# A transformer layer with 32 experts: the first half of the last weight place moved from x's buffer to that of x's transposes, the experts' operands into x's buffer, a shorter choice of experts, x's additions later

### What does this kernel compute?

```python
hz = rmsnorm(x, norm_moe[l]).reshape(T, D_MODEL)
g_logits = hz @ w_router_group[l] + b_router_group[l]          # 4 groups
g_prob, g_idx = lax.top_k(softmax(g_logits), 1)
e_in = the 8 expert logits of the chosen group
w_top, e_idx = lax.top_k(softmax(e_in), 2)                     # 2 experts of that group
gates = g_prob * (w_top / sum(w_top))
...
for e in range(32):
    he = silu(hz @ w_exp_gate[l, e]) * (hz @ w_exp_up[l, e])   # 1024 -> 512
    y = y + comb[:, e:e + 1] * (he @ w_exp_down[l, e])         # 512 -> 1024
x = x + y
return rmsnorm(x, norm_final)
```

### What was edited?

The arena grows by 256 columns. `hT`, the transposes of x, now lies right before the attention's projections and thus is the first half of the last place; it is free when the logits of tile 1 are finished. SyncE orders this half then (`filled(sp, "logit1")`) and no longer after the additions of x. What the experts keep moves into x's buffer (`gu`, `O`, `O_last`, one gain), and `xe` is split in two halves elsewhere. The additions of x (`begin_y`) are put later: one between the gather and gate and up, two behind the second half of the gather. The counts' maximum is taken later, the final norm's gains come in one load ahead of that half in place of five later ones, the choice of experts has one operation less and one that is shorter by its scaled constants, and one operation instead of two fills a tile of `Pg`.

```diff
--- before.py
+++ after.py
@@ -198,17 +198,17 @@
 
 
         ring = [sb(f"ring{i}", [P, 8, 512]) for i in range(RING)]
-        arena = sb("arena", [P, 28300])
+        arena = sb("arena", [P, 28556])
         used = [0]
 
         def take(n):
             used[0] += n
-            assert used[0] <= 28300, used
+            assert used[0] <= 28556, used
             return arena[:, used[0] - n:used[0]]
 
+        xe_f = take(256)
         xn_f = take(2048)
         xn = xn_f.rearrange("p (t d) -> p t d", t=NT)
-        hT = take(2048).rearrange("p (k t) -> p k t", k=KD)
         yT_f = take(4096)
         y_f, T_f = yT_f[:, 0:2048], yT_f[:, 2048:4096]
         hvo_f = take(4096)
@@ -226,7 +226,9 @@
         DB1 = DB + 1
         vb = cv_f[:, 0:NT * HB * DB1].rearrange("p (t h d) -> p t h d", t=NT, h=HB)
         Cs = cv_f[:, NT * HB * DB1:NT * HB * DB1 + HB * DB1]
-        x_sb = take(2048).rearrange("p (t d) -> p t d", t=NT)
+        x_f = take(2048)
+        x_sb = x_f.rearrange("p (t d) -> p t d", t=NT)
+        hT = take(2048).rearrange("p (k t) -> p k t", k=KD)
         qkv_f = take(2048)
         qaT = qkv_f[:, 0:1024].rearrange("p (c t) -> p c t", c=4)
         kaT = qkv_f[:, 1024:1280]
@@ -379,13 +381,12 @@
                   flat(ring[2]), flat(ring[3]), last_place]
         assert len(places) == N_PLACES
 
-        gain_f = [cst[:, K_TRIU:K_TRIU + 512], last_place[:, 2048:2560]]
-        hT_f = hT.rearrange("p k t -> p (k t)")
-        xe, gu = hT_f[:, 0:512].rearrange("p (k s) -> p k s", k=KD), hT_f[:, 512:1024]
-
-        O = hT_f[:, 1024:1536]
-        O_last = hT_f[:, 1536:2048]
-
+        xe_halves = [f.rearrange("p (k s) -> p k s", k=KD // 2) for f in (cst[:, K_TRIU:K_TRIU + 256], xe_f)]
+        gu = x_f[:, 0:512]
+
+        O, O_last = x_f[:, 512:1024], x_f[:, 1024:1536]
+
+        gain_f = [x_f[:, 1536:2048], last_place[:, 2048:2560]]
 
         posm = cv_f[:, 0:2 * NE].rearrange("p (t n) -> p t n", t=NT)
         comb = cv_f[:, 68:132].rearrange("p (t n) -> p t n", t=NT)
@@ -407,8 +408,8 @@
             at[0] += 2 * n
             return cv_f[:, at[0] - 2 * n:at[0]].rearrange("p (t n) -> p t n", t=NT)
 
-        lg, gq, ohg, el, above, key, share, sel, top, top_key = (
-            r3(36), r3(4), r3(4), r3(32), r3(32), r3(32), r3(32), r3(32), r3(8), r3(8))
+        lg, gq, ohg, el, key, share, sel, top, top_key = (
+            r3(36), r3(4), r3(4), r3(32), r3(32), r3(32), r3(32), r3(8), r3(8))
         gmax, gsum, mr, rr, g1, minus_gmax, minus_e1 = (r3(1) for _ in range(7))
         e1, e2 = top[:, :, 0:1], top[:, :, 1:2]
         cmaxf = cv_f[:, at[0]:at[0] + 1]
@@ -439,7 +440,6 @@
 
         s_logit_e, s_route, s_route_e, s_M, s_cnt = sem("s_logit_e"), sem("s_route"), sem("s_route_e"), sem("s_M"), sem("s_cnt")
         s_pos = sem("s_pos")
-        s_begun = sem("s_begun")
         s_last_down, s_last_o, s_left_y, s_right_y = sem("s_last_down"), sem("s_last_o"), sem("s_left_y"), sem("s_right_y")
         s_last_left = sem("s_last_left")
         s_gained, s_outn_act, s_gain_pe, s_gain_sb = sem("s_gained"), sem("s_outn_act"), sem("s_gain_pe"), sem("s_gain_sb")
@@ -548,8 +548,9 @@
             load(sp, 6)
             filled(sp, "F15P3")
             load_half(sp, N_PLACES - 1, 1)
-            sp.wait_ge(s_begun, 1)
-            sp.wait_ge(s_x2n, 2)
+            sp.dma_start(gain_rows, norm_final.rearrange("(r c) -> r c", c=P)).then_inc(s_gain, 16)
+
+            filled(sp, "logit1")
             load_half(sp, N_PLACES - 1, 0)
             sp.wait_ge(s_gu_quarter, 1)
             for i in BY_QUARTERS:
@@ -560,14 +561,7 @@
             for i in BY_QUARTERS:
                 wait_release(sp, i, 1)
                 load_half(sp, i, 1)
-            for i in range(N_PLACES + 4, LATE_HALVES[0][0] - 1):
-                wait_release(sp, i, 1)
-                load(sp, i)
-            gains_ = norm_final.rearrange("(r c) -> r c", c=P)
-            for lo, n, cols in ((0, 8, slice(0, 64)), (0, 4, slice(64, 128)), (4, 2, slice(64, 128)), (6, 1, slice(64, 128)),
-                                (7, 1, slice(64, 128))):
-                sp.dma_start(gain_rows[lo:lo + n, cols], gains_[lo:lo + n, cols]).then_inc(s_gain, 16)
-            for i in range(LATE_HALVES[0][0] - 1, LATE_HALVES[0][0]):
+            for i in range(N_PLACES + 4, LATE_HALVES[0][0]):
                 wait_release(sp, i, 1)
                 load(sp, i)
             for group in LATE_HALVES:
@@ -738,7 +732,7 @@
                 for k in range(4 * half, 4 * half + 4):
                     for j in range(4):
                         e = j // 2
-                        mm = nc.tensor.matmul(bank[6][32 * j:32 * j + 32, :], xe[:, k, SLOTS * e:SLOTS * (e + 1)],
+                        mm = nc.tensor.matmul(bank[6][32 * j:32 * j + 32, :], xe_halves[k // 4][:, k % 4, SLOTS * e:SLOTS * (e + 1)],
                                               w[j][:, (k % 4) * 512:(k % 4 + 1) * 512], start=(k == 0), stop=(k == KD - 1))
                     if k == 1 and quarter_read is not None:
                         mm.then_inc(quarter_read, 1)
@@ -811,23 +805,22 @@
             begin_y(0, 0)
             b = open_job("pos1")
             nc.tensor.matmul(b[:, 0:32], ones, sel[:, 0, :], start=True, stop=False)
-            begin_y(0, 1)
             pe.wait_ge(s_M, 2)
             close_job("pos1", nc.tensor.matmul(b[:, 0:32], strict, sel[:, 1, :], start=False, stop=True))
-            begin_y(1, 0)
             pe.wait_ge(s_pg, 1)
             pe.wait_ge(s_x2n, 2)
             for k in range(4):
                 mm = gather_one(k, 1, first=False)
             mm.then_inc(s_gat_half, 1)
-            begin_y(1, 1).then_inc(s_begun, 1)
+            begin_y(0, 1)
             gate_up_first(0)
             gather_half(1).then_inc(s_gat, 1)
+            begin_y(1, 0)
+            begin_y(1, 1)
+            gate_up_second(0)
             b = open_job("cnt")
             nc.tensor.matmul(b[:, 0:32], ones, sel[:, 0, :], start=True, stop=False)
             close_job("cnt", nc.tensor.matmul(b[:, 0:32], ones, sel[:, 1, :], start=False, stop=True))
-            gate_up_second(0)
-            taken(pe, "cnt", "dve")
             for G in range(LAST):
                 if G == 2:
 
@@ -837,6 +830,8 @@
                     gate_up(G)
                 reached(pe, s_o, G)
                 gather(G + 1)
+                if G == 0:
+                    taken(pe, "cnt", "dve")
                 turn(G)
                 pe.wait_ge(s_sg, G + 1)
                 turn_select(bank[6]).then_inc(s_stt, 1)
@@ -857,7 +852,7 @@
                     w = [arrived(pe, NUMBER[G, e, 2], f2) for e in range(2)]
                     down_half(f2, w).then_inc(read, 1)
                 if G == LAST - 2:
-                    pe.wait_ge(s_gain, 80)
+                    pe.wait_ge(s_gain, 16)
                     spread_gain(0)
                     pe.wait_ge(s_gain_sb, 1)
             pe.wait_ge(s_st, LAST + 1)
@@ -958,18 +953,17 @@
                 settle()
                 did(V.tensor_reduce(mr[:, t, :], ohg[:, t, :], AX_X, ALU.max))
                 settle()
-                did(V.tensor_scalar(ohg[:, t, :], ohg[:, t, :], mr[:, t, :], 1.0, ALU.is_equal, ALU.subtract))
-                settle()
-                did(V.scalar_tensor_tensor(c3(el[:, t, :], 4), over(ohg[:, t, :], EG), -NEG, c3(lg[:, t, 4:36], 4),
-                                           ALU.mult, ALU.add))
+                did(V.scalar_tensor_tensor(c3(el[:, t, :], 4), over(ohg[:, t, :], EG), mr[:, t, :], c3(lg[:, t, 4:36], 4),
+                                           ALU.subtract, ALU.add))
                 settle()
                 did(V.max(out=top[:, t, :], in_=el[:, t, :]))
                 settle()
 
-                did(V.tensor_scalar(above[:, t, :], el[:, t, :], e2[:, t, :], 2.0 * NE, ALU.is_gt, ALU.mult))
+
                 did(V.scalar_tensor_tensor(key[:, t, :], el[:, t, :], e2[:, t, :], ranks_e, ALU.is_equal, ALU.mult))
                 settle()
-                tt(key[:, t, :], key[:, t, :], above[:, t, :], ALU.add)
+                did(V.scalar_tensor_tensor(key[:, t, :], el[:, t, :], e2[:, t, :], key[:, t, :], ALU.is_gt, ALU.add))
+                settle()
                 did(V.max(out=top_key[:, t, :], in_=key[:, t, :]))
                 settle()
                 did(V.tensor_scalar(sel[:, t, :], key[:, t, :], top_key[:, t, 1:2], None, ALU.is_ge), s_M)
@@ -981,10 +975,8 @@
                 return slice(2 * pair + e, 2 * pair + e + 1) if isinstance(pair, int) else bass.ds(2 * pair + e, 1)
 
             def select_tile(pair, t):
-                for e in range(2):
-                    ins = V.tensor_scalar(Pg[:, t, SLOTS * e:SLOTS * (e + 1)], slots[:, 0:SLOTS], posm[:, t, place_of(pair, e)],
-                                          None, ALU.is_equal)
-                return ins
+                both = slice(2 * pair, 2 * pair + 2) if isinstance(pair, int) else bass.ds(2 * pair, 2)
```

(8 more changed lines are left out.)

### What did one profiled run look like?

One profiled execution on the slowest core, in us unless ns is written; L12 is line 12 of the kernel. 1 busy time (PEld: TensorE's weight loads), 2 busy tenths in 40 slices (PEclk: granted clock), 3 DMA queues, 4 the chain that ended last, 5 costly groups with the idle time before them and its releaser, 6 DMA issues.

```text
span 707.3 us, 8982 instructions
## 1 busy us (share of the span) xinstructions
PE 558.4 (79%) x3759; PEld 346.9 (49%) x3759; DVE 221.8 (31%) x537; ACT 82.1 (12%) x186; POOL 8.0 (1%) x19
## 2 busy tenths in 40 slices
PE   6999999999999999994764937649376493766973
PEld 5875558888998885441322403224032240323422
DVE  2367447858646563220202202022020210202101
ACT  2122213101012031000000000000000000000012
POOL 0000000000000000000000000000000000000000
PEclk9999999999999999997968979688796887968898
DMA  8998252420854898999999999999999999999993
GB/s 296 386 383 224 71 176 69 150 86 1 336 221 160 353 381 317 429 426 430 427 424 429 427 428 427 427 428 425 429 426 427 427 428 429 427 428 421 422 406 142
DMA packets 39805, 239.61 MB, mean 339 GB/s; under 512 B 4839, under 2 KB 7252, under 8 KB 26836
## 3 DMA queue, kind: packets, MB, share of 16 engines
q1 hardware_dynamic: 38332, 237.51, 82.5%
q10 hardware_dynamic: 1432, 1.51, 1.0%
HBM read 237.76 MB, written 1.25 MB: 338 GB/s over the span
## 4 chain that ended last, share of the span: by engine, by line
PE 57%; DMA 36%; SPq 3%; DVE 2%; issue 1%; ACT 0%; POOL 0%; DVEq 0%; ACTq 0%; POOLq 0%
DMA arena<-in_w_exp_up_dram 22%; DMA ring<-in_w_exp_up_dram 11%; PE bank L741 11%; PE bank L1612 9%; PE bank L1382 8%; PE bank L722 5%; PE bank L800 4%; PE bank L1396 4%; PE bank L1608 4%; SPq L504 3%; PE bank L1370 2%; PE bank L1456 2%; PE bank L779 2%; DMA arena<-in_w_exp_down_dram 2%; PE bank L1665 1%; PE bank L1645 1%
## 5 line engine op out<-in xcount | busy, mean ns | idle before, releaser
L741 PE MATMUL bank<-ring,arena 128*32 128x512 f32 x608 | 138.1, 692 | 62.6 <-DMA arena<-in_w_exp_up_dram 41.9
L741 PE MATMUL bank<-arena 128*32 128x512 f32 x416 | 121.2, 710 | 58.5 <-DMA ring<-in_w_exp_up_dram 44.4
L1061 DVE TENSOR_TENSOR arena<-bank,arena 128x256 f32<-128x256 f32 x32 | 13.6, 425 | 328.9 <-PE bank L722 328.9
L741 PEld LDWEIGHTS bank<-ring,arena 128*32 128x32 f32 x608 | 34.2, 125 | 107.7 <-issue 107.7
L741 PEld LDWEIGHTS bank<-arena 128*32 128x32 f32 x416 | 29.5, 128 | 111.5 <-issue 109.1
L722 PEld LDWEIGHTS bank<-arena 128*128 128x128 f32 x512 | 58.5, 192 | 14.1 <-issue 13.4
L722 PE MATMUL bank<-arena 128*128 128x64 f32 x512 | 61.0, 277 | 0.0
L1382 PE MATMUL bank<-arena,ring 128*128 128x256 f32 x256 | 56.5, 379 | 0.0
L1382 PEld LDWEIGHTS bank<-arena,ring 128*128 128x128 f32 x256 | 48.2, 190 | 7.4 <-issue 1.1
L1612 PE MATMUL bank<-ring,arena 128*128 128x256 f32 x192 | 42.9, 380 | 0.2 <-DVE arena L2014 0.2
L800 PE MATMUL bank<-arena 128*32 128x512 f32 x256 | 40.2, 595 | 0.0
(11 more groups left out here) (228 smaller groups left out, 535.5 us busy)
## 6 DMA issues: line engine op xcount, KB each, us to landing
ring<-in_w_exp_up_dram SPq DMA_DIRECT2D x17, 2048.0 KB, 39.2
ring<-in_w_exp_gate_dram SPq DMA_DIRECT2D x15, 2048.0 KB, 34.9
arena<-in_w_exp_gate_dram SPq DMA_DIRECT2D x13, 2048.0 KB, 35.2
ring<-in_w_exp_down_dram SPq DMA_DIRECT2D x13, 2048.0 KB, 30.5
arena<-in_w_exp_down_dram SPq DMA_DIRECT2D x13, 2048.0 KB, 30.6
arena<-in_w_exp_up_dram SPq DMA_DIRECT2D x12, 2048.0 KB, 39.3
ring<-in_w_in_dram SPq DMA_DIRECT2D x5, 2048.0 KB, 15.6
arena<-in_w_exp_down_dram SPq DMA_DIRECT2D x7, 1024.0 KB, 24.2
```

The source lines that it names most:

```text
L741: mm = nc.tensor.matmul(bank[6][32 * j:32 * j + 32, :], xe[:, k, SLOTS * e:SLOTS * (e + 1)], w[j][:, (k % 4) * 512:(k % 4 + 1) * 512], sta ...
```

### What were the times without the change?

| | |
|---|---|
| median of 3 runs | 709.08 us (708.59 to 709.15) |
| profiled execution | 709.15 us, span 707.3 us |
| TensorE busy | 558.4 us (79%), weight load 346.9 us |
| VectorE busy | 221.8 us (31%) |
| ScalarE busy | 82.1 us (12%) |
| SyncE queue | 237.51 MB, 82.5% of 16 DMA engines' span |
| chain that ended last | TensorE 57%, DMA 36%, SyncE's queue 3%, VectorE 2% |

### Did it help?

The kernel needs nearly the same time, 0.21% less.

The kernel after takes 707.09 us (median of 20 executions, 706.03 to 711.37), the kernel before beside it 708.95 us (707.88 to 710.39). The ratio is 0.9979, 95% interval 0.9971 to 0.9988, so it is 1.5 us (0.9 to 2.1) faster. It is not simply the quotient of the medians, which is 0.9974; that of the means is 0.9980. The executions of the kernel after fall into two groups, 16 of 20 at 706.03 to 707.40 us (mean 706.98) and 4 at 709.52 to 711.37 us (mean 710.1), with nothing between. Those of before show no such gap; their mean is 709.02 us.

What follows compares the result with a forecast made beforehand. The experts' weights were taken to bound the kernel, so DMA transfer lost before about 276 us counts. Quarters ordered 0.7 us earlier, their data flowing from 270.5 instead of 271.9 us, sum to 1.4 us: 707.7 us, between 706.5 and 708.8.

Steps and rivals of the forecast that it cites:

- That the DMA bounds, and that a hole is lost for good: Experts' weights from about 276 us: DMA moves about 427 GB/s without a hole; earlier, 266 to 270 us loses 2.8 us.
- The sum of 1.4 us: At the hole near 266 to 270 us: quarters' data flow from 270.5 us instead of 271.9, behind the early half.
- The half was to keep the DMA busy to about 269.25 us: Last place's first half, ordered at logit1's end, about 262 us: its 1 MB keeps the DMA busy another 2.45 us.
- The quarters were to be ordered 0.7 us earlier: Quarters' order, behind the first eight matmuls of gate and up: at about 269.2 us instead of 269.91.
- the shorter choice: Choice of experts, ahead of the quarters: loses a 0.23 us and a mostly overlapped 0.24 us operation, about 0.4 us with waits.
- the gather matrix: Filling it ahead of the gather, called selecting in one operation: takes off 0.15 us more before the quarters' order.
- the five small loads: Taken out of the busy DMA stream: no price in the profile's rows, so no gain was counted.
- The later second half of gate and up: Behind the second gather and two additions: starts 0.5 us later, costs nothing with over 1 us queued; without slack 709.8 us.
- work on the chain: Additions of x, 0.92 us each: one still stands between the gather and gate and up's first matmuls, as before.

### Why was the prediction right, and what it had not seen?

**The outcome.** The change makes the kernel 1.5 us faster (ratio 0.9979, 0.9971 to 0.9988), and the main cause is the first half of the last weight place, 1 MB that is now ordered at 261.5 us in place of 268.0 and so is moved while the DMA otherwise has nothing. It is seen best in *lost transfer*: what the DMA failed to move in the 28 us in which the experts begin, against the 427 GB/s that it moves afterwards. That was 4.66 us in the old kernel and 2.95 us in the new one. With this load alone put back behind an addition of x, all other parts kept, it was 4.39 us, and the kernel took 708.42 us where the new one took 707.09 (ratio to before 0.9997, 0.9985 to 1.0008). With the same load ordered behind the four quarters the kernel took 709.57 us, ratio 1.0019, no faster than before.

**That the DMA bounds, and that a hole is lost for good: right.** The prediction read 160 and 90 GB/s from 266 to 270 us against 427 later as 2.8 us lost. In the profile after, 1.7 us less is lost in the 28 us around the hole, and some 410 us further on the last weights, counted from a load ahead of the change, still land 1.6 us earlier. Nearly all of it is kept.

**The sum of 1.4 us: near what was measured, with its own steps too large.** The half was to keep the DMA busy to about 269.25 us; the row for 266 to 268 us has 436 GB/s and that for 268 to 270 us 147, which puts the end near 268.7 us, or 269.1 with the 0.4 us that this execution was early from its start. The quarters were to be ordered 0.7 us earlier, though the two terms given for it, 0.4 for the shorter choice and 0.15 for the gather matrix, make 0.55; counted from the load ahead of them they were ordered 0.46 us earlier. The choice of tile 1, from its first operation to the end of its last, took 2.78 us before and 2.49 after, 0.3 us less and not 0.4. Two of its twelve operations are gone, not one: dropping the one of 0.23 us saved 0.21, dropping the overlapped one 0.08, as the operation behind it now waits for its neighbour. Filling the gather matrix took 0.39 us before and 0.23 after, as forecast. With 0.46 in place of 0.7 the same sum gives about 1.2 us, and 1.6 arrived at the last weights. The 0.4 us between them are not traced to a term.

**Luck in the total.** The times meet the forecast closer than its steps do. The 20 executions of the new kernel fall into a lower group of 16 (706.03 to 707.40 us) and an upper one of 4 (709.52 to 711.37). The lower group's mean is 2.0 us below that of the old kernel, and the last weights account for 1.6 of it. The upper group takes 0.6 us back, so the means differ by 1.4. The forecast had neither of these two. Where the other 0.4 us come from is open. The old kernel with only the five small loads replaced is 0.5 us faster in the mean than the old kernel, with weights that land no earlier (442.5 us behind that same load, 442.3 before), and with only the shorter choice it is 0.8 us faster, with 0.1 us at the weights. So some half microsecond or more lies between the old kernel's times and those of the others that no profile from that load on explains. In its profile the old kernel is also 0.4 to 1.3 us later through its first 16 us than eight of the nine others; one execution each does not show that it is so as a rule.

**The shorter choice: worth more with the early load than without.** In the new order, with the old choice put back, 3.34 us of transfer were lost and the last weights landed 0.3 us later than with the short one. In the old order the short choice alone made the quarters 0.34 us earlier, but only 0.1 to 0.2 us reached the last weights. The times of that kernel (ratio 0.9988, 0.9978 to 0.9997) say more than its profile, which stays open.

**The later second half of gate and up: right.** It was to start 0.5 us later. The loads that wait for it were ordered 0.65 us later, counted from the load ahead of the change (24.66 us for 24.01), and the DMA moved 418 to 430 GB/s from 278 to 284 us, with no hole there. **The five small loads: nothing seen.** With them replaced by one early load alone the last weights landed no earlier, and the kernel took 708.64 us against 709.14, ratio 0.9996 (0.9988 to 1.0005).

**What the prediction left out: the additions had kept TensorE busy.** It priced them as work on the chain and did not ask what stands in their place. The change opens two waits of 0.61 and 0.62 us, with 0.4 us of work between them, for the choice and for the gather matrix. In 9 of 32 executions of the new kernel the time was 709.41 to 711.37 us, in the other 23 it was 706.03 to 707.40 us. In a profile of an execution of such an upper group (of the kernel with the half behind the quarters) the granted clock was 0.51, the lower level, from 266 to 268 us, just behind the two waits; the gather took 1.68 us for 1.10, the addition behind it 2.02 for 1.08, and the quarters were ordered 1.7 us late. With useless copies in the two waits none of 8 executions was in the upper group, and with one addition put back in the first wait none of 11; both have the ratio 0.9970, and their last weights landed as early as the new kernel's (440.6 and 440.8 us behind the load ahead of the change, for 440.7). So the upper group adds about 1 us to the mean: the mean of the 32 is 707.83 us and that of the lower group 706.85 us.

That the two waits together bring the upper group is what these runs point to. It is not shown past doubt: the two kernels without it ran on one chip, and neither the new kernel nor another with both waits was run beside them there, so that a chip without the upper group stays a rival. That the clock is the whole of the 3.5 us is not shown either. The profile accounts for 1.7 us, the profiled execution had also begun 1.0 us later than a profiled one of the new kernel's lower group, and no execution of the new kernel itself was profiled in its upper group.

The Trainium skill, TensorE: Matmul & The Clock Gate, section A second HAM failure mode: psum-queue depth-cycling, tells of a kernel whose TensorE idles briefly and often between groups of matmuls, so that its clock swings between the two levels and the throughput falls. The profile with the granted clock of 0.51 behind two short waits agrees in kind; here it is a single fall, and the idle time comes from waiting for VectorE's results.

### What carries over to other kernels?

Where a stream of weights bounds the rest of the kernel, look for the DMA's last hole and ask which transfer could be ordered earlier if its place in memory were another one: 1 MB moved into the hole was worth 1.4 us of lost transfer, while a chain shorter by 0.34 us without it brought 0.1 to 0.2 us at the last weights. When work is taken out of TensorE's stream, look at what it had been covering: with two waits of 0.6 us in a row most executions lost nothing and the rest 3.5 us, and with one such piece of work left in a wait none of 11 did. When two profiles are compared to a few tenths of a microsecond, count from an event just ahead of the change, and look at all the times, not the median alone.

### What did the runs show of the hardware?

- In one execution TensorE's granted clock fell to the lower level (0.51 from 266 to 268 us) behind two waits of 0.62 us each, after it had been 1.00 for more than 30 us of full work, and was back at 1.00 from 270 us on. The same two waits stand in the profile of the kernel after, where the clock stayed at 1.00 from 264 to 272 us.
- Executions are shifted against each other by the first 16 us of the kernel, in which its first loads land. The same matmul of the first projections began at 14.5 to 16.0 us in ten profiles of kernels that do the same work up to there, and 0.5 us apart in two profiles of the kernel after. The shift then stays the same: the load ordered at 252.5 to 253.9 us follows that matmul by 237.98 or 237.99 us in all ten.
- The quarters (0.5 MB each, 4 KB rows) start slowly. In the kernel after, the DMA was busy for 0.95 of 270 to 272 us and moved 231 GB/s. Before, it was 0.90 and 270 GB/s from 272 to 274 us. That part of the hole is still there after the change.
